# Norm steps of a two-layer transformer kernel: ScalarE's and VectorE's order of steps, and where TensorE transposes

### What does this kernel compute?

```python
def layer_norm(x, w=None, b=None):
    mu = jnp.mean(xf, -1, keepdims=True)
    var = jnp.mean(jnp.square(xf - mu), -1, keepdims=True)
    y = (xf - mu) * lax.rsqrt(var + NORM_EPS)      # then * w + b, where given
...
for layer in range(DEPTH):
    y_l, y_c = mixer(modulate(x, sh1, sc1), modulate(ctx, csh1, csc1), ...)      # ends in @ w_out
    x = post_norm(x, g1 * y_l, ln1_w[layer], ln1_b[layer])     # layer_norm(ALPHA*x + y, w, b)
    x = post_norm(x, g2 * swiglu(modulate(x, sh2, sc2), w_gate_up[layer], w_down[layer]),
                  ln2_w[layer], ln2_b[layer])                  # modulate: layer_norm(x)*(1+scale)+shift
```

### What does the change do?

In norms (0, 1), (0, 2) and (1, 1), ACT's order within a step becomes: `xn` of tile n-2, square of n-1, modulate n-2, first root of n, round n-2 (the square stood behind modulate). DVE's order becomes: affine of n-1, low part of n-3, modulated half of n-2, statistics of n, second scale of n-1 (before: second scale of n-2, low part of n-3, affine of n-1, statistics of n, modulated half of n-2). In the affine, the first elementwise step no longer stands behind the reciprocal of the standard deviation; this holds for the last norm too. PE's first three transposes (layer 0) or the first (layer 1) move within the tile-by-tile pass to the chunks named in `NORM_SPOT`. Three `keep_clock` counts change: 44 to 32, 44 to 42, 30 to 18.

```diff
--- before.py
+++ after.py
@@ -41,6 +41,7 @@
 SEGMENTS = {"win": [4] * 9, "modB": [0] * 8, "modG": [0] * 4, "wout": [4] * 4,
             "gu0": [4] * HALF, "dn0": [4, 4, 3, 3, 4, 4], "gu1": [4] * HALF, "dn1": [4, 4, 3, 4, 4, 3]}
 KEPT = (3, 8)
+NORM_SPOT = {(0, 1): (3, 4, 7), (0, 2): (3, 3, 5), (1, 1): (1,)}
 MOD_BLOCKS = {"modA": [0, 1, 2, 3], "modB": [6, 7, 8, 9], "modG": [4, 5], "modC": [10, 11]}
 START_TILES = [2, 3, 0, 4, 1, 5]
 
@@ -928,7 +929,7 @@
                             if j == KC - 1:
                                 mm.then_inc(sem("own_used") if n == NT - 1 else sem("win_acc"), 1)
                             if n == 0 and j in (4, 7):
-                                keep_clock(1, 44)
+                                keep_clock(1, 32 if j == 4 else 42)
                             if (n, j) in ((0, 4), (0, 7), (2, 4)):
                                 transposes(key, {(0, 4): 3, (0, 7): 4, (2, 4): 5}[n, j])
                     g += 8
@@ -1347,10 +1348,8 @@
                             mm.then_inc(ring_used, 1)
                         elif j == 7:
                             mm.then_inc(sem(seg + "_acc"), 1)
-                        if nt == 4 and n == 3 and j == 3 and key != (DEPTH - 1, 2):
-                            transposes(key, 0)
-                    if nt > 4 and n >= 3 and key != (DEPTH - 1, 2):
-                        transposes(key, n - 3)
+                        if n >= 3 and key != (DEPTH - 1, 2) and j == NORM_SPOT[key][n - 3]:
+                            transposes(key, n - 3)
 
             def gate_up(l, fh):
                 lo_col, width, parts = (0, 384, 2) if l < DEPTH - 1 else (CTX, 512, 1)
@@ -1402,7 +1401,7 @@
                     key, nt = (l, 1), len(tiles_of(l))
                     n_parts = nt // 2
                     for n in ([1, 2] if n_parts == 2 else []):
-                        keep_clock(0, (30, 44)[n - 1])
+                        keep_clock(0, (18, 44)[n - 1])
                         transposes(key, n)
                     rest = list(range(3, nt))
                     steps = [(f, r) for r in range(n_parts) for f in range(2)]
@@ -1522,7 +1521,7 @@
                 if not last:
                     act.wait_ge(col_read, cols_done(*norm_cols(key)))
                 for step in range(nt + 2):
-                    for s, n in ((3, step - 2), (4, step - 2), (2, step - 1), (5, step - 2), (1, step)):
+                    for s, n in ((3, step - 2), (2, step - 1), (4, step - 2), (1, step), (5, step - 2)):
                         if not 0 <= n < nt:
                             continue
                         t = tiles[n]
@@ -2039,39 +2038,40 @@
                                               mod_col[:, 2 * which, k, stream:stream + 1], ALU.mult, ALU.add)
                     done(ins, "h_half")
 
-                for step in range(len(tiles) + 3):
-                    for s in (2, 1, 0):
-                        n = step - s
-                        if s == 1:
-                            low_part(step - 3)
-                        if not 0 <= n < len(tiles):
-                            continue
-                        t = tiles[n]
-                        if s == 0 and first:
-                            first(n, t)
-                            link(half_stats(t, 0, 1))
-                            variance(t, 0, "var1")
-                        elif s == 1:
-                            if first:
-                                need(dve, "sd1", key, n + 1)
-                                link(v.reciprocal(st[:, t, 15:16], st[:, t, 14:15]))
-                                if n == 0:
-                                    need(dve, "norm_in", key[0], 32 * key[1])
-                                link(v.scalar_tensor_tensor(X[:, t, :], X[:, t, :], st[:, t, 12:13], bc[:, 2, :],
-                                                            ALU.subtract, ALU.mult))
-                                if last:
-                                    done(v.scalar_tensor_tensor(X[:, t, :], X[:, t, :], st[:, t, 15:16], bc[:, 3, :],
-                                                                ALU.mult, ALU.add), "x_ready")
-                                    continue
-                                link(v.scalar_tensor_tensor(X[:, t, :], X[:, t, :], st[:, t, 15:16], bc[:, 3, :],
-                                                            ALU.mult, ALU.add, accum_out=st[:, t, 17:18]))
-                            done(v.tensor_scalar_mul(st[:, t, 29:30], st[:, t, 17:18], 1.0 / D), "mean2")
-                        elif s == 2 and not last:
-                            need(dve, "sd2", key, n + 1)
-                            link(v.reciprocal(st[:, t, 32:33], st[:, t, 31:32]))
-                            done(v.scalar_tensor_tensor(st[:, t, 33:34], st[:, t, 29:30], -1.0, st[:, t, 32:33],
-                                                        ALU.mult, ALU.mult), "scale2")
+                def affine(n):
+                    t = tiles[n]
+                    if n == 0:
+                        need(dve, "norm_in", key[0], 32 * key[1])
+                    link(v.scalar_tensor_tensor(X[:, t, :], X[:, t, :], st[:, t, 12:13], bc[:, 2, :], ALU.subtract, ALU.mult))
+                    need(dve, "sd1", key, n + 1)
+                    link(v.reciprocal(st[:, t, 15:16], st[:, t, 14:15]))
+                    if last:
+                        done(v.scalar_tensor_tensor(X[:, t, :], X[:, t, :], st[:, t, 15:16], bc[:, 3, :],
+                                                    ALU.mult, ALU.add), "x_ready")
+                        return
+                    link(v.scalar_tensor_tensor(X[:, t, :], X[:, t, :], st[:, t, 15:16], bc[:, 3, :],
+                                                ALU.mult, ALU.add, accum_out=st[:, t, 17:18]))
+                    done(v.tensor_scalar_mul(st[:, t, 29:30], st[:, t, 17:18], 1.0 / D), "mean2")
+
+                def second_scale(n):
+                    t = tiles[n]
+                    need(dve, "sd2", key, n + 1)
+                    link(v.reciprocal(st[:, t, 32:33], st[:, t, 31:32]))
+                    done(v.scalar_tensor_tensor(st[:, t, 33:34], st[:, t, 29:30], -1.0, st[:, t, 32:33],
+                                                ALU.mult, ALU.mult), "scale2")
+
+                nt = len(tiles)
+                for step in range(nt + 3):
+                    if 0 < step <= nt:
+                        affine(step - 1)
+                    low_part(step - 3)
                     modulate_half(step - 2)
+                    if step < nt:
+                        first(step, tiles[step])
+                        link(half_stats(tiles[step], 0, 1))
+                        variance(tiles[step], 0, "var1")
+                    if 0 < step <= nt and not last:
+                        second_scale(step - 1)
 
             def prepare(l):
 
```

### What did one profiled run look like?

How to read it: one execution, slowest core, us unless ns; L and a number is a source line. 1 busy time by engine, 2 the same in 40 slices (tenths; PEclk the granted TensorE clock), 3 DMA queues, 4 the chain that set the end, 5 groups by cost and what they waited for, 6 DMA issues and landing times.

```text
span 1673.2 us, 23515 instructions
## 1 busy us (share of the span) xinstructions
PE 1612.9 (96%) x9450; PEld 1375.2 (82%) x9450; DVE 782.7 (47%) x1209; ACT 429.3 (26%) x917; POOL 864.7 (52%) x850
## 2 busy tenths in 40 slices
PE   7999999998999999999999989999999999999997
PEld 5788666777999988899998778776778988788885
DVE  4452355558663325454543683825657321420037
ACT  5512465415400021100001073216534200200011
POOL 4643143644464445444455571613576577676772
PEclk9999999999999999999999999999999999999999
DMA  9321234111453211335551220210023452233321
GB/s 344 104 74 53 83 104 139 55 60 46 123 151 110 92 58 56 101 117 161 178 167 60 70 79 23 76 51 9 15 79 100 132 148 93 94 101 101 101 88 51
DMA packets 161226, 160.91 MB, mean 96 GB/s; under 512 B 6504, under 2 KB 120280, under 8 KB 161120
## 3 DMA queue, kind: packets, MB, share of 16 engines
q1 hardware_dynamic: 140784, 121.40, 23.9%
q10 hardware_dynamic: 20336, 38.03, 7.1%
HBM read 157.31 MB, written 2.10 MB: 95 GB/s over the span
## 4 chain that ended last, share of the span: by engine, by line
PE 84%; DVE 7%; ACT 5%; issue 2%; POOL 1%; DMA 0%; ACTq 0%; POOLq 0%; SPq 0%; DVEq 0%
PE ps L793 24%; PE ps L795 24%; PE ps L794 24%; PE ps L1071 2%; PE ps L1095 2%; ACT probs L1666 1%; PE ps L1117 1%; DVE resid L2060 1%; ACT hbuf L1554 1%; DVE act_lo L1994 1%; ACT probs_more L1666 1%; DVE resid L2066 1%; PE ps L877 1%; PE ps L916 1%; DVE st L2011 1%
## 5 line engine op out<-in xcount | busy, mean ns | idle before, releaser
L713 POOL TENSOR_SCALAR ring_hi<-stage 128x512 fp32r<-128x512 f32 x352 | 249.4, 708 | 549.1 <-PE ps L795 538.8
L716 POOL TENSOR_TENSOR ring_lo<-stage,ring_hi 128x512 fp32r<-128x512 f32 x352 | 487.7, 1386 | 29.3
L793 PE MATMUL ps<-act_hi,ring_hi 128*128 128x384 f32 (+2 forms) x1088 | 379.0, 348 | 0.0
L795 PE MATMUL ps<-act_hi,ring_lo 128*128 128x384 f32 (+2 forms) x1088 | 377.9, 347 | 0.0
L794 PE MATMUL ps<-act_lo,ring_hi 128*128 128x384 f32 (+2 forms) x1088 | 377.8, 347 | 0.0
L793 PE MATMUL ps<-ring_hi,act_hi 128*128 128x512 f32 (+1 forms) x700 | 279.1, 399 | 5.7 <-POOL ring_lo L716 2.7
L795 PE MATMUL ps<-ring_hi,act_lo 128*128 128x512 f32 (+1 forms) x700 | 271.5, 388 | 0.0
L794 PE MATMUL ps<-ring_lo,act_hi 128*128 128x512 f32 (+1 forms) x700 | 271.1, 387 | 0.0
L794 PEld LDWEIGHTS ps<-act_lo,ring_hi 128*128 128x128 f32 x1088 | 204.6, 188 | 13.2
L795 PEld LDWEIGHTS ps<-act_hi,ring_lo 128*128 128x128 f32 x1088 | 204.5, 188 | 13.2
L793 PEld LDWEIGHTS ps<-act_hi,ring_hi 128*128 128x128 f32 x1088 | 204.6, 188 | 12.9
(11 more groups left out here) (272 smaller groups left out, 2083.1 us busy)
## 6 DMA issues: line engine op xcount, KB each, us to landing
stage<-in_w_gate_up_dram SPq DMA_DIRECT2D x88, 512.0 KB, 5.1
mod_stage<-in_w_mod_dram ACTq DMA_DIRECT2D x56, 512.0 KB, 4.2
stage<-in_w_in_dram SPq DMA_DIRECT2D x18, 1024.0 KB, 5.1
stage<-in_w_down_dram SPq DMA_DIRECT2D x16, 1024.0 KB, 5.1
stage<-in_w_mod_dram SPq DMA_DIRECT2D x12, 1024.0 KB, 5.2
start_mod<-in_w_mod_dram SPq DMA_DIRECT2D x16, 512.0 KB, 9.9
stage<-in_w_down_dram SPq DMA_DIRECT2D x8, 768.0 KB, 4.5
stage<-in_w_out_dram SPq DMA_DIRECT2D x16, 256.0 KB, 4.7
```

Of the source, the lines that this page charges most:

```text
L713: nc.gpsimd.tensor_scalar(hi_, stage[:, par, j * 512:(j + 1) * 512], 1.0, 0.0, ALU.mult, ALU.add).then_inc(w_hi, 1)
L716: nc.gpsimd.tensor_tensor(lo_, stage[:, par, j * 512:(j + 1) * 512], hi_.bitcast(F32), ALU.subtract).then_inc(w_ready, 1)
L793: nc.tensor.matmul(o, a_hi, b_hi, start=first, stop=False)
L795: return nc.tensor.matmul(o, a_lo, b_hi, start=False, stop=last)
```

### How long did it take before?

| | |
|---|---|
| time, median of 3 | 1677.23 us (1675.29 to 1677.97) |
| profiled execution: its time, span | 1675.32 us, 1673.2 us |
| PE busy | 1612.9 us, 96% |
| POOL busy | 864.7 us, 52% |
| DVE busy | 782.7 us, 47% |
| ACT busy | 429.3 us, 26% |
| chain that ended last | PE 84%, DVE 7%, ACT 5%, issue 2% |

### Faster or slower?

The kernel needs nearly the same time, 0.38% less.

The changed kernel takes 1671.53 us (median of 8 runs, 1669.61 to 1672.86) against 1677.61 us for the kernel before in the same rounds; the ratio is 0.9962, 95% interval 0.9953 to 0.9972. It is 6 us faster, where 14 us were forecast, and 0.5 us above the range given (1657.5 to 1671). Its profiled execution has a span of 1668.3 us.

The account below looks back on a forecast made before the run. PE was taken to bound the kernel, waiting 15.2 us for xn at three inner norms. Gains of 5 + 5.6 + 3.9 + 1.7 + 1.7 = 17.9 us, less about 4 us of new waits, gave 14 us: 1663.5 us, between 1657.5 and 1671.

Parts of the forecast that it names:

- the square in ACT's gap and the affine ahead of the low part: Inner norms: the square of 1.4 us fills ACT's idle time; later tiles' xn come some 4 to 5 us earlier per norm.
- the sum: Whole kernel: 5 + 5.6 + 3.9 + 1.7 + 1.7 = 17.9 us, before about 4 us returning as new waits.
- new waits: On PE: about 4 us of the 17.9 us return, from transposes earlier in its queue and fewer fillers.
- Fillers were counted one for one: Dropped fillers, 0.12 us each, counted as gain: 1.6 us in norm (0, 2), 1.4 us in (1, 1).
- The clock did not come back: After norm (1, 1)'s 2.2 us idle the clock averages 0.57 over 4 us; without the gap about 1.7 us return.
- The last norm: Last norm, where DVE sets the end: four tiles' 0.43 us stands for the root covered by the affine's first step, 1.7 us.
- 1683 us: Slower case: early transposes precede xn, PE stands over 2 us each, clock halves after three norms, 3 us per gap; slower 0.03.

### Why was the prediction wrong in size?

The direction was right: the kernel became faster, by 0.38% (ratio 0.9962, 0.9953 to 0.9972), 6.1 us where 14 were forecast.

**The cause of the gain, and of its size.** The kernel became faster by less waiting for xn, fewer fillers and a shorter last norm; it gained 6 us and not 14 mainly because TensorE (PE) then stood 4.6 us for the low part `act_lo`, for which it had not waited in the norms before, and because its clock did not recover. In the profiled executions the span fell from 1673.2 to 1668.3 us. PE's waits in the three inner norms, between the products, fell by 3.1 us net (15.2 to 12.1 us), 26 filler matmuls (3.0 us) were gone, and the last norm became 1.3 us shorter; against that, PE did more of its work at the lower clock. By the granted clock over PE's busy time, this cost 3.4 us of work before (1.7 near 1003 us of the span and 1.7 near 1297) and 5.6 us after (1.7 near 310, 1.7 near 999 and 2.2 near 1292). Of the 9 us that these two executions are short of the forecast's 14, the waits are 4.4 (7.5 forecast net, 3.1 measured), the clock behind the gap of norm (1, 1) 2.2 (1.7 us forecast to come back, about 0.5 more lost), the last norm 0.4, and 2.2 lie in the first stretch, which holds no changed code.

By parts: with VectorE's (DVE's) low part back ahead of its affine and ScalarE's (ACT's) square back behind its modulation, what stays of the change (the early places of the transposes, the dropped fillers, the affine's first step ahead of its root, DVE's modulated half ahead of the statistics) took 0.23% off the time (ratio 0.9977, 0.9966 to 0.9987), 3.9 us. The two new orders together add some 0.15% (0.9977 to 0.9962; the intervals overlap, so their size is not well fixed). With the transposes alone at their old places, the ratio was 0.9994, so undoing the places cost 0.32%; undoing one of the two orders alone cost still more (0.5% for the square, 1.2% for the low part), as told below.

**The step that failed: PE's waits were followed to xn and no further.** The prediction held that the square in ACT's gap and the affine ahead of the low part bring the later tiles' xn, the input of PE's transposes, 4 to 5 us earlier per norm, and the sum took 11.5 of 15.2 us of waiting for xn off PE's path. In norm (0, 1) the first part held: the fifth tile's transposes come 4.2 us earlier (70.5 us after the gates ahead of the norm before, 66.3 after) and the last xn 4.9 us earlier. In norms (0, 2) and (1, 1) the last xn came only 3.6 and 2.6 us earlier. But PE's next product needs `act_lo`, the low part, and DVE, with no work taken from it, now does that behind the affine of a later tile, 4.0 us from 1287.60 to 1291.6 us in norm (1, 1). In norm (0, 1) PE stood 2.15 us for it and in norm (1, 1) 2.48 us. So the waits at the inner norms went from 15.2 us to 7.5 for xn plus 4.6 for act_lo, a net of 3.1 us. The 4 us taken off for "new waits" were put to early transposes and fewer fillers, not to this. That the order causes the wait was shown by one swap: with the low part ahead of the affine in the last such step of norm (1, 1) alone, the wait vanished and the product started 3.3 us earlier; 2.71 us of waiting then stood before the last transposes instead. The waits of that norm were as long as before the swap (4.9 us against 4.7), and the stretch was 1.7 us shorter which by the traces is the clock alone: it stayed at full. DVE's order there is a trade between two waits of PE.

**Fillers were counted one for one.** The sum took 3.0 us for 26 dropped matmuls. With the old counts put back the time was 1670.94 us (ratio 0.9970 against 0.9962), and PE's waits were 2.2 us shorter: most of a dropped filler is idle time again, because the tile behind it is no earlier. By the waits, 0.8 us was theirs; the two ratios are too close to fix it.

**The clock did not come back.** The sum took 1.7 us for it. In norm (1, 1) after the change PE stands 1.4 us ahead of the third transposes and 2.5 us behind them, and the granted clock is 0.61 over the next 4 us, against 0.57 over 4 us before: most of both stretches is at 1.2 GHz. The gap was not removed, only moved. With the swap just told the clock stayed at 1.00 there. Over whole executions the clock went the wrong way too: the mean granted clock was 0.993 to 0.998 in 34 executions of the kernel before (mean 0.996) and 0.992 to 0.995 in the eight of the changed kernel (mean 0.994). By estimate, 0.002 of 1670 us is some 3 us of work, of which the part that falls where PE is idle costs nothing.

**The last norm** was right in its mechanism and a little over-sized: 1.7 us forecast, 1.3 measured (247.5 to 246.2 us). Each tile is 5.44 us instead of 5.73, since of the 0.43 us about 0.1 came back as idle time behind the affine.

**The early transposes had the wrong sign.** The prediction counted them as a cost only: part of the 4 us of new waits, and at worst waits of over 2 us each with the clock falling, for which it gave 1683 us without adding them up (three gaps at 3 us on 1677 us make 1686). They waited 0.5, 1.2 and 1.7 us, and putting them back cost 5 us. In that run PE's waits rose by only 1.1 us, but two gaps of 1.90 and 2.15 us came close together in norm (0, 1) and the granted clock was 0.50 and 0.74 over the next 8 us, about 3 us of work; over its eleven executions the mean clock was 0.991 against 0.994.

**The two orders are one decision.** The square early with the low part first took 1690.21 us (1.0085): ACT modulates behind the square, DVE does the affine behind the low part, and the queues become a ring of 10 to 12 us per tile. The square late with the affine first took 1679.55 us (1.0016). Either order alone, on top of the new places, is slower than the kernel before; with neither the ratio is 0.9977, and with both 0.9962. Nothing in the prediction spoke of this, since it priced each move by the idle time it fills.

**VectorE's steps stretch beside GpSimd.** The affine's second step takes 1.28 us in the last norm, where GpSimd has nothing to do, and in norm (1, 1) 1.28 us twice while GpSimd is idle, then 1.32 and 1.98 us beside its splits, the longest where it is busy 3.92 of 4 us. This lengthens DVE's part of a tile, by how much in all no run isolates. The Trainium skill, "SBUF — State Buffer", section "SBUF: two separate sides", says that VectorE and GpSimd lock a shared port pair for whole instructions, among others for VectorE operations with two SBUF inputs against GpSimd operations that read SBUF. By that rule, the longer affine is time spent blocked. The trace agrees in place and direction: the step of 1.98 us began at 1289.43 us, while a split of GpSimd ran until 1290.34, and GpSimd's next split, which takes 0.62 us elsewhere in this norm, then took 1.59. No run here took the splits away to prove it.

What stays open: how the 3.9 us divide over the places, the fillers, the affine's first step and DVE's modulated half, of which none was run with the two orders old; and how the 0.15% of the pair divides over the norms, since single executions of the same code differ by 1 to 2 us in a stretch.

### What carries over to other kernels?

When an in-order engine's steps are reordered to bring one result forward, list all results that the bound engine waits for next, not only the one the wait names now, and see which of them the reordering pushes back. Orders of two engines that feed each other must be tried together: write down for each step of one what it needs of the other, and look for a ring. A filler or a wait in front of an item whose time another chain sets is worth little by itself (0.8 of 3.0 us here); count what moves that chain, and look at the clock behind every gap that is left.

### What did the runs show of the hardware?

The same gap had different consequences for TensorE's clock. In norm (0, 1), with the code of that norm the same, PE stood 2.15 us for `act_lo` in the changed kernel and 2.14 us in the run with the old filler counts. The window right behind the gap, first in the changed kernel and then in the run with the old fillers (columns as above, PEclk third from the end):

```profile
427.00:431.00 4.00, 3.58 (x30) 3.58 (x31) 2.85 (x8) 3.94 (x9) 3.38 (x3) 1.00 0.00 0
```

```profile
427.00:431.00 4.00, 4.00 (x22) 4.00 (x23) 2.83 (x7) 3.60 (x7) 2.77 (x3) 0.58 0.01 2
```

In the first the clock stayed at full, in the second most of 4 us ran at 1.2 GHz, 1.7 us of work ((1 - 0.58) x 4). In the run with the low part moved in norm (1, 1) alone a gap of 2.71 us was followed by a clock of 1.00. So the length of a gap alone does not tell whether the clock falls, and two executions can differ by over 1 us for no more than that. Stretches with no changed code differ in the same way: 355.7 us before and 357.9 after from the start to the first gates, with a granted clock of 1.00 and 0.96 over the 40 us from 300 to 340.
